# A hybrid decoder layer on eight cores: where the low parts of the weight panels are made, and how the first stage is fed

### What is the reference?

```python
h = rmsnorm(x, g_pre); u = h @ w_in                     # one projection, split into parts
q_m, k_m, v_m, o_m, z_m, i_m, f_m, q_s, k_s, v_s, z_s, q_c, z_c = split(u)
q_m, k_m = silu(causal_conv4([q_m, k_m]))               # mLSTM: 4 heads x 128
h_m = mlstm(q_m, k_m, v_m, i_m, f_m)                    # decayed scores, state, gates
y_m = sigmoid(o_m) * head_rmsnorm(h_m) * silu(z_m)
y_s = head_rmsnorm(stick_breaking(q_s, k_s, v_s)) * silu(z_s)     # 4 heads x 64, causal
k_c, v_c = split(rmsnorm(mem, g_mem) @ w_mem_kv)
y_c = head_rmsnorm(softmax(q_c @ k_c.T) @ v_c) * silu(z_c)        # 4 heads x 64
out = x + rmsnorm(concat(y_m, y_s, y_c) @ w_out, g_post)
```

### What does the change do?

- The low parts of all panels but the four of the output go from GpSimd to VectorE, each as one instruction of 128 x 2048; `out3` goes the other way. So GpSimd makes `out2`, `out3`, `out0`, `out1` and nothing else. Scaling the keys (`k_s`) and the memory keys and values also goes from GpSimd to VectorE.
- The warm-up has 24 products in place of 10.
- x turned arrives feature by feature with all 1024 tokens (the first feature in two halves), and the four key groups go on together. The parameters are the first transfer on ScalarE's queue.
- The factors are spread by ten transposes in place of ten products.
- `q_sc` comes ahead of the first key part, and `sb_scores(0)` ahead of the last two parts of `key_part(0, 1, ...)`.
- `oz0` (the gates' projection) comes ahead of `v_m1_0`, with other banks; on ScalarE the high parts of the output panels come earlier among the copies of the values, `out1`'s ahead of copy 6. A third of `o_m1` is done ahead of the last `add_state`.
- VectorE's list takes the new steps in at given places.

```diff
+SPLIT = ["mem_k", "mem_v", "v_s", "k_m0", "q_s", "q_c", "q_m0", "v_m0", "k_m1", "q_m1", "z_c", "z_s", "v_m1",
+         "o_m0", "z_m0", "o_m1", "z_m1", "out2", "out3", "out0", "out1"]
+LOW_POOL = ["out2", "out3", "out0", "out1"]
...
+BANK |= {f"v_m1_{OWN}": 1, "oz0": 0}
+BANK |= {f"v_m1_{t}": (1, 2, 3)[t % 3] for t in range(OWN)}
...
-WARM_UP = 10
+X_PARTS = [(0, slice(0, HALF)), (0, slice(HALF, S))] + [(k, slice(0, S)) for k in range(1, KT)]
+WARM_UP = 24
...
+            for n, (k, tok) in enumerate(X_PARTS):
+                sp.dma_start(x_raw[:, k, tok], x_t[:, k, tok]).then_inc(s_xt[n], 16)
...
+            for name in LOW_POOL:
+                pool.wait_ge(w_hi, SPLIT.index(name) + 1)
...
-                ins.then_inc(w_lo, 1)
+                ins.then_inc(w_lo_pool, 1)
...
+            for k in range(KT):
+                if k % 2 == 0:
+                    pe.wait_ge(ks_hi, k // 2 + 1)
+                for i, ready in enumerate((hi_done, lo_done)):
+                    for half in range(2):
+                        pe.wait_ge(ready, k + 2 if k else half + 1)
+                        for a in range(2):
+                            keys_of(half, a, 2 * k + i, 2 * k + i + 1)
+                if k in (4, 6):
+                    keys_low(k // 2 - 2)
+            pe.wait_ge(ks_lo, KT // 2)
             for half in range(2):
...
+                        last = pe.transpose(bank(4 + m // 4, P, P * (m % 4)), rsx[:, m:m + 1].broadcast_to([P, P]),
+                                            ident[:, :])
...
+            tokens("q_sc", ("q_s", "q_c"), OWN)
             key_part(0, 0, 0)
-            tokens("q_sc", ("q_s", "q_c"), OWN)
...
             key_part(0, 1, 0)
+            sb_scores(0)
+            mem_turn(0)
             key_part(0, 1, 1)
             key_part(0, 1, 2)
-            sb_scores(0)
-            mem_turn(0)
...
+            tokens("oz0", ("o_m0", "z_m0"), OWN)
             values(1, 0)
-            tokens("oz0", ("o_m0", "z_m0"), OWN)
...
-            tokens_of(0, "o_m1", 0, LOW)
+            tokens_of(0, "o_m1", 0, KT)
+            add_state(1, 3)
+            own_values(1)
+            tokens_of(0, "o_m1", KT, LOW)
...
             act.dma_start(pt[:, :], params).then_inc(s_par, 16)
-            for n in range(1, KT // 2):
+            for n in range(KT // 2):
...
+            for h in range(H):
+                act.wait_ge(ks_scaled, h // 2 + 1)
...
+            conv_sigmoid("k", 3)
             gate_sigmoid(0)
+            high("z_m1")
+            copy_values(1, 1, V_ORDER[1])
+            high("out2")
+            copy_values(1, 2, V_ORDER[2])
+            copy_values(1, 3, V_ORDER[3])
+            high("out3")
             copy_values(1, 4, V_ORDER[4])
-            high("out2")
+            high("out0")
             copy_values(1, 5, V_ORDER[5])
-            high("out3")
             turned_high(2, yt_m[0], PW, 0)
+            high("out1")
             copy_values(1, 6, V_ORDER[6])
-            high("out0")
             copy_values(1, 7, V_ORDER[7])
-            high("out1")
...
             def low(name):
...
+                dve.wait_ge(w_hi, SPLIT.index(name) + 1)
...
+            for t in range(4):
+                values_scaled(t)
+            low("k_m0")
+            values_scaled(4)
+            low("q_s")
+            values_scaled(5)
+            low("q_c")
+            dve.wait_ge(bc_ready, 1)
+            dve.wait_ge(ks_copied, 4)
+            for m in range(2):
+                dve.tensor_tensor(k_s[:, m, :], k_s[:, m, :], rs_bc[:, :], ALU.mult).then_inc(ks_scaled, 1)
+            values_scaled(6)
+            low_part_of_keys(0)
+            values_scaled(7)
...
+            low("q_m0")
+            sb_scan(0)
+            sb_share(0)
...
             sb_share(1)
+            low("v_m0")
             sb_turned(1, 0)
...
             sb_turned(3, 0)
+            low("k_m1")
             sb_turned(3, 1)
...
+            low("q_m1")
+            low("z_c")
+            low("z_s")
             dve.wait_ge(cols_ready, 1)
...
+            low("v_m1")
             first_values(0)
...
+            low("o_m0")
...
+            low("z_m0")
             conv_taps("k", 3)
...
+            turned_low(1, yt_sc, HALF, H)
             conv_gate("k", 3)
...
+            low("o_m1")
             gate_pair(0)
             pair_factors(0)
             pair_out(0)
+            low("z_m1")
+            weighted_keys(1, 0)
...
-            low("out3")
...
+        turned = own_x.T.reshape(KT, P, S).transpose(1, 0, 2)
```

More of the change, by code:

```diff
@@ L278, in hybrid_block @@
         s_ks = [sem(f"s_ks{i}") for i in range(KT // 2)]
-        s_xt = [sem(f"s_xt{i}") for i in range(KT)]
+        s_xt = [sem(f"s_xt{i}") for i in range(KT + 1)]
         s_x = [sem(f"s_x{i}") for i in range(3)]
@@ L460, in _ @@
                                pattern=[[1, P]], channel_multiplier=-1).then_inc(consts_ready, 1)
[L462 to L467, removed]
+            for name in LOW_POOL:
+                pool.wait_ge(w_hi, SPLIT.index(name) + 1)
                 raw, hi, lo = w_raw(name), w_part(name, 0), w_part(name, 1)
-                for k in range(0, KT, PIECE):
-                    ks = slice(k, k + PIECE)
+                for k in range(0, KT, 2):
+                    ks = slice(k, k + 2)
                     ins = pool.tensor_tensor(lo[:, ks, :], raw[:, ks, :], hi[:, ks, :].bitcast(F32), ALU.subtract)
-                ins.then_inc(w_lo, 1)
[L474 to L503, removed]
+                ins.then_inc(w_lo_pool, 1)
         @block.tensor
@@ L988, in squares, with keys_high @@
                 act.sem_inc(sq_act, 1)
-            act.wait_ge(s_par, 16)
-            for n in range(KT // 2):
+            def keys_high(n):
                 act.wait_ge(s_ks[n], 16)
@@ L995, in _ @@
                 func(w_part("k_s", 0)[:, ks, :], w_raw("k_s")[:, ks, :], ACT.Copy).then_inc(ks_hi, 1)
-                x_high(0, n)
-            for n in range(KT // 2):
-                x_high(1, n)
+            keys_high(0)
+            act.wait_ge(s_par, 16)
+            for n in range(3):
+                x_high(n)
+            for n in range(1, KT // 2):
+                keys_high(n)
+                x_high(2 * n + 1)
+                x_high(2 * n + 2)
             high("mem_k")
@@ L1246, in _ @@
             dve.wait_ge(warm_ready, 1)
+            low("v_s")
             dve.wait_ge(s_x[0], 16)
@@ L1263, in low_part_of_keys, with values_scaled @@
                                   head_part(k_stack, h)[:, h, :].bitcast(F32), ALU.subtract).then_inc(ks_lowed, 1)
-            for t in range(NT):
+            def values_scaled(t):
                 dve.wait_ge(pj_done, G[f"v_s{t}"] + 1)
@@ L1395, in _ @@
             conv_scale("k", 0)
-            sb_scan(0)
-            sb_share(0)
             sb_scan(1)
```

146 lines of the change are left out of this document (57 added, 89 removed).

### What does the profiler show before the change?

One profiled execution on the slowest core, in us unless ns is written; L12 is line 12 of the kernel. 1 busy time (PEld: TensorE's weight loads), 2 busy tenths in 40 slices (PEclk: granted clock), 3 DMA queues, 4 the chain that ended last, 5 costly groups with the idle time before them and its releaser, 6 DMA issues.

```text
span 266.1 us, 3997 instructions; the slowest of 8 cores (257.4 to 266.1 us)
## 1 busy us (share of the span) xinstructions
PE 241.3 (91%) x1617; PEld 218.2 (82%) x1617; DVE 152.8 (57%) x228; ACT 118.3 (44%) x163; POOL 109.0 (41%) x92
## 2 busy tenths in 40 slices
PE   6299989999999959999999998969999999889691
PEld 5278879899999736887799998868989999779591
DVE  0368657365279615528695890584795854645604
ACT  1376598265146076432255092212349307442312
POOL 4000006608990042510002659940815954959300
PEclk9689999999999997999799999997999999999998
DMA  4999999983004840000083315300073439400002
GB/s 90 238 277 328 346 321 350 320 289 142 1 2 100 203 170 2 0 0 2 0 325 150 102 58 166 149 4 0 10 305 121 197 128 357 149 2 0 2 0 79
DMA packets 10258, 36.51 MB, mean 137 GB/s; under 512 B 1024, under 2 KB 3072, under 8 KB 7680
## 3 DMA queue, kind: packets, MB, share of 16 engines
q1 hardware_dynamic: 9520, 35.17, 39.1%
q10 hardware_dynamic: 720, 1.08, 2.1%
HBM read 34.68 MB, written 0.52 MB: 132 GB/s over the span
## 4 chain that ended last, share of the span: by engine, by line
PE 54%; DMA 11%; ACT 10%; DVE 10%; POOL 7%; SPq 4%; issue 2%; POOLq 0%; DVEq 0%; ACTq 0%
PE ps L532 36%; DMA m_raw<-in_mem_t 8%; POOL ht L471 4%; POOL wvs_lo L471 3%; DMA w_raw<-in_w_in 3%; ACT w_hi L955 3%; PE ps L919 2%; PE ps L928 2%; SPq L379 2%; PE ps L673 2%; DVE q_in L1344 2%; DVE k_m L1361 2%; PE ps L684 2%; SPq L375 1%; PE ps L653 1%
## 5 line engine op out<-in xcount | busy, mean ns | idle before, releaser
L471 POOL TENSOR_TENSOR w_lo<-w_raw,w_hi 128x512 fp32r<-128x512 f32 x40 | 54.6, 1395 | 88.4 <-ACT w_hi L955 88.4
L532 PE MATMUL ps<-ht,w_hi 128*128 128x512 f32 x192 | 52.7, 425 | 6.0 <-DVE ht L1214 6.0
L532 PEld LDWEIGHTS ps<-ht,w_hi 128*128 128x128 f32 x192 | 38.2, 206 | 14.7 <-issue 7.0
L532 PE MATMUL ps<-w_hi,ht 128*128 128x256 f32 x320 | 42.7, 285 | 0.0
L532 PEld LDWEIGHTS ps<-w_hi,ht 128*128 128x128 f32 x320 | 40.0, 191 | 0.2
L955 ACT ACTIVATE w_hi<-w_raw 128x2048 fp32r<-128x2048 f32 (+1 forms) x17 | 27.4, 1610 | 21.8 <-DMA w_raw<-in_w_in 17.4
L532 PE MATMUL ps<-ht,w_lo 128*128 128x512 f32 x96 | 25.7, 408 | 0.0
L471 POOL TENSOR_TENSOR wvs_lo<-wvs_raw,wvs_hi 128x528 fp32r<-128x528 f32 x4 | 8.1, 2062 | 38.7 <-ACT wvs_hi L955 38.7
L532 PE MATMUL ps<-w_lo,ht 128*128 128x256 f32 x160 | 22.4, 283 | 0.0
L532 PEld LDWEIGHTS ps<-ht,w_lo 128*128 128x128 f32 x96 | 18.5, 197 | 3.8
L532 PEld LDWEIGHTS ps<-w_lo,ht 128*128 128x128 f32 x160 | 20.6, 192 | 0.0
(11 more groups left out here) (262 smaller groups left out, 428.2 us busy)
## 6 DMA issues: line engine op xcount, KB each, us to landing
w_raw<-in_w_in SPq DMA_DIRECT2D x10, 1024.0 KB, 7.2
x_raw<-in_x_t SPq DMA_DIRECT2D x8, 512.0 KB, 16.4
w_raw<-in_w_mem_kv SPq DMA_DIRECT2D x2, 1024.0 KB, 19.0
xr<-in_x SPq DMA_DIRECT2D x2, 1024.0 KB, 25.6
xr<-in_x SPq DMA_DIRECT2D x1, 2048.0 KB, 18.9
wk_raw<-in_w_in SPq DMA_DIRECT2D x2, 1024.0 KB, 7.3
wt_raw<-in_w_in SPq DMA_DIRECT2D x2, 1024.0 KB, 5.8
x_raw<-in_w_out SPq DMA_DIRECT2D x2, 1024.0 KB, 9.0
```

The lines of the kernel that those rows point to most:

```text
L471: ins = pool.tensor_tensor(lo[:, ks, :], raw[:, ks, :], hi[:, ks, :].bitcast(F32), ALU.subtract)
L532: last = pe.matmul(dst, stat(i, k), move(j, k), start=(n == 0), stop=(n == 3 * KT - 1))
```

### How fast was the old version?

| | |
|---|---|
| median of 3 runs | 268.64 us (267.00 to 269.28) |
| the profiled execution | 267.88 us |
| its spans by core, first to last instruction | 257.4 to 266.1 us, core 6 the longest |
| busy on core 6 | PE 241.3 us (91%), DVE 152.8 (57%), ACT 118.3 (44%), POOL 109.0 (41%) |
| moved on core 6 | 36.51 MB |

### Did it help?

The kernel now needs 5.0% less time.

The changed kernel took 256.38 us (median of four runs, 253.87 to 259.09; two of the four were disturbed, and the comparison leaves them out). Against the kernel before beside it the ratio is 0.9496, 95% interval 0.9392 to 0.96. Measured again later it took 254.33 us (253.22 to 255.43), ratio 0.9533 (0.9494 to 0.9573). The forecast was 256.5: faster, by about the amount that came. Its own sum was made for the profiled execution, 256.3 (the 0.8 from there to the median it named but did not add); that came out at 253.87, so 14.0 us were gained there where 11.6 had been counted.

The account below looks back on a forecast made before the run. TensorE, busy nearly throughout, bounds the kernel; its waits, half-clock stretches and needless work can be won. Core 6's terms sum to 11.6 us, 266.1 to 254.5, execution 256.3; forecast 256.5 us, range 250 to 264.

Parts of the forecast that it names:

- Start, 1.0: First stage up to the factors: x's bytes land sooner, while the transfer of `mem` covers TensorE's end; gain 1.0 us.
- the upper end that the forecast kept: First stage: 4.9 us at most, 3.0 from x moving at 336 GB/s and 1.9 from TensorE against the factors.
- that core's sum: Core 4: start, spread, order, 0.7, last stage and GpSimd's last low part gain 6.3 us together, giving 254.2.
- Transposes, 1.1: Spreading the factors: ten products took 2.23 us, ten transposes take 1.1, all on TensorE's path; gain 1.1 us.
- Order, 1.2: Ahead of head 0's scores: softmax ready 18.8 us after `v_s7`, wait falls from 2.70 to 1.5; gain 1.2 us.
- Clock, 3.2: Half-clock stretches behind the waits of 2.70 and 2.09 go if those waits go or fall to about 1 us; gain 3.2.
- 0.7 and 2.1: Waits at 161 and at 178 for `weighted_keys` go once GpSimd no longer holds VectorE; gains 0.7 and 2.1 us.
- Last stage 0.3: Last stage: waits of 1.19 and 0.39 go, 1.6 us, against a new wait of 1.3; net gain 0.3 us.
- GpSimd's last part 2.0: Ahead of the output at 248.70: TensorE's wait of 2.01 us for GpSimd's last low part goes; gain 2.0 us.
- The new wait of 1.3 for copy 6: Last stage: `add_state(1, 2)` waits 1.3 us for values copy 6, now behind `out1`'s high part on ScalarE.
- The rival that GpSimd still holds VectorE there: Last stage: five VectorE steps each wait for a GpSimd piece, 7 us in all, giving 263.5; chance 0.05.
- VectorE as the wait: Rival: VectorE's in-order list gets some 35 us more; two or three low parts uncovered give 261 to 264; chance 0.11.

### Why was the prediction right, and where its steps were not?

The mechanism held: TensorE's waits behind VectorE and GpSimd go, and VectorE does not become the bound, as long as the last stage is ordered for it. By its steps, on core 6:

- *Start, 1.0.* 0.87 by the start of `v_s4` (60.56 to 59.69). The size was right, for this core and by the experiments for the slowest in general, the reason was not: the product with `mem` no longer waits, and TensorE, short of x for 2.84 us and then at half clock, is itself late. The forecast had the transfer of `mem` set the end of the stage; it is x. It also had full clock from the first key product on: that held on all cores up to 18 us, but from 18 to 24 us four of them have 0.72. On core 4 the start gave 4.7 (`v_s7` ended 5.84 earlier, 75.80 to 69.96, 1.1 of it by the transposes), near the upper end that the forecast kept; these 3.7 more are about half of the 7.7 by which that core's sum was short, and 2.0 are the last stage's.
- *Transposes, 1.1.* The ten, which are ten instructions where the products were 20, take 1.0 up to the next start, and with the start's 0.87 the 1.98 is whole.
- *Order, 1.2.* The times were right: the scores came 18.94 after `v_s7` (18.8 forecast) with a wait of 1.31 (1.5 forecast). The comparison was wrong. The gain was counted against the kernel before, where the issue of `q_m0` stood 12.0 behind `v_s7`; what brought it to 7.4 is that VectorE scales and splits the keys early. Without that the issue stands 12.0 behind `v_s7` still (76.04 to 88.06 on core 7 of the kernel before with low parts and last stage new), with it and the old order 7.8 (71.96 to 79.75 on core 1, whose issue is shown above), and 8.6 with the old start as well (74.39 to 82.94 on core 1). With the new order VectorE's fourth low part of the keys sets it, which the forecast named without a time, and not the end of the queries' product (5.8 after `v_s7`, 72.51 to 78.27, where the forecast had 6.4). So the old order has no wait at all, and the new one costs its 1.31 and what the clock does behind it.
- *Clock, 3.2.* Half of it, 1.7. The stretch behind 170.13 is gone, the one behind the scores is not: the rule that a wait of about 1 us leaves the clock alone came from one row, and 1.31 us was followed by 0.77 in the window from 90 to 96.
- *0.7 and 2.1.* Both gone, and back with the low parts on GpSimd. From 124.83 to 161.04 core 6 gained 2.37; most of the 1.7 beyond the 0.7 is the half-clock stretch around the row at 128.76 above, which the forecast had not counted and which hangs on no wait that went: the 0.56 ahead of it stands in both kernels. That part of the gain was luck.
- *Last stage 0.3 and GpSimd's last part 2.0.* 4.27 came between 185.39 and 248.70: the waits of 1.19 and 2.01 went, and one of 0.61 in the kernel before (at 239.38, not in the earlier trace rows), which the forecast had not counted. The new wait of 1.3 for copy 6 did not come: `out1`'s high part began 6.5 us after `v_m1_3` ended, as the load took about 6.2 and not the 8.1 of the earlier trace rows:

```profile
213.83 0.28 PE L494 MATMUL ps<-w_lo,ht 128*128 128x256 f32 x1
...
220.42 1.92 ACT L923 ACTIVATE ht<-x_raw 128x2048 fp32r<-128x2048 f32 x1
222.79 0.47 ACT L923 ACTIVATE v_m<-ps,rsx 128x256 f32<-128x256 f32 x1 [0.45 <-PE ps L494]
```

  and copy 6 waits for TensorE, not TensorE for it. The 0.39 at 223.36, which the forecast had counted as gone, stayed. The forecast put the 1.19 to VectorE's steps beside GpSimd; it is the order's, since with the low parts back on GpSimd and the new last stage neither it nor the 2.01 is there. The rival that GpSimd still holds VectorE there did not come either: while GpSimd makes the output's low parts (209.76 to 229.73) the weighted keys take 0.69 us, as at 162.11.
- *VectorE as the wait.* The rival lost with the change as it is, and is what happens as soon as the last stage is left out: one place, 4.7 us, and the clock behind it. The 35 us that it was argued from were 33.3, and left VectorE only 5.0 busier.

So the forecast came out right with one term of the wrong sign (the order: plain by the traces, likely by the times), one half filled (the clock) and two too small (the last stage, and on core 4 the start), with a half-clock stretch that went by luck. They cancelled on the slowest core: that the total came within 0.2 us of the first measurement is luck, that the low parts and the last stage carry it is not.

### What carries over to other kernels?

Count a reordering against the kernel as the other parts of the change leave it, not against the kernel before: a wait may be gone already, and the order that was made to cover it then uncovers another. When work goes from one in-order engine to another, look for the place in the new list behind which the most is queued; one low part behind a late gate took back some three quarters of the gain here (0.9868 against 0.9496 and 0.9533), and more of it in the kernel before (0.9949 against 0.9638). And a gain on the slowest core is partly which core had the late x and the half clock in that execution: compare the same step on several cores before a term is sized by one.

### What did the runs show of the hardware?

The same wait can be followed by half clock or not. In the second profile of the changed kernel cores 4 and 7 do the same work up to the same wait of 0.56 us; first core 4, then core 7:

```profile
117.57 2.00 PE L640 MATMUL ps<-v_s,sb_room 128*128 128x64 f32 x16 [0.56 <-DVE sb_room L1375]
...
121.66 3.76 PE L494 MATMUL ps<-ht,w_lo 128*128 128x512 f32 x8
...
116.95 2.00 PE L640 MATMUL ps<-v_s,sb_room 128*128 128x64 f32 x16 [0.56 <-DVE sb_room L1375]
...
120.47 2.09 PE L494 MATMUL ps<-ht,w_lo 128*128 128x512 f32 x8
```

Their windows from 120 to 126 us, in the same order (the granted clock is the third number from the end):

```profile
120.00:126.00 6.00, 6.00 (x16) 4.14 (x16) 3.38 (x3) 1.18 (x2) 0.00 (x0) 0.52 0.00 0
...
120.00:126.00 6.00, 6.00 (x42) 5.42 (x42) 4.77 (x5) 1.03 (x1) 0.00 (x0) 1.00 0.41 117
```

At 0.52 core 4 is near the lower of the two levels, 1.2 of 2.4 GHz, and by the turn of the shares (126.93 against 123.35) it has lost 3.0 us beyond the 0.62 that it was behind. Ahead of the scores it is the same. In the first profile of the changed kernel waits of 0.95 to 1.10 us left three cores at full clock and 1.31 did not; in the second 1.41 did not, on core 1, and 1.47 did, on core 6 (eight products behind it took 3.02 and 2.08 us). So the length of one wait does not tell whether the clock falls, and a term for it should keep both ends.
